# Weight stream of a hybrid decoder layer: loads of 256 KB in place of 1 MB

## The edit

A load is now half a tile: 128 rows of 2 KB, 256 KB, contiguous in memory. A slot of the ring holds one tile, filled by two loads that count on the same semaphore; there are 22 slots and 6 more, the same bytes as before. PE waits for each tile by itself, and a slot is loaded again when its one tile is done. The extra semaphores of the split first loads go; x takes four slots in place of two, in the same pieces.

```diff
-CH = 2
-SLOTS = 11
-MORE = 3
-JOIN = 39
-LOADS = ([("x", 0), ("w", 0), ("x", 1), ("w", 1), ("w", 2), ("g", 0)] + [("w", i) for i in range(3, N_ALL // CH)])
+SLOTS = 22
+MORE = 6
+JOIN = 78
+PARTS = 2
+PW = TW // PARTS
+LOADS = ([("x", 0), ("w", 0), ("x", 1), ("x", 2), ("x", 3)] + [("w", t) for t in range(1, 6)]
+         + [("g", 0), ("w", 6), ("w", 7), ("g", 1)] + [("w", t) for t in range(8, N_ALL)])
...
-        ring = sb("ring", [P, SLOTS, CH * TW])
+        ring = sb("ring", [P, SLOTS, TW])
...
-                        sp.wait_ge({"w": tile_done, "g": gwlo_ready}[held], CH * (h + 1))
+                        sp.wait_ge({"w": tile_done, "g": gwlo_ready}[held], h + 1)
                 elif slot == SLOTS:
                     sp.wait_ge(tile_done, n_lru(KC - 1) + 1)
-                sp.dma_start(slot_of(slot), src[kind][i]).then_inc(stream_loaded[slot], 16)
...
+                for i in range(PARTS):
+                    cols = slice(i * PW, (i + 1) * PW)
+                    sp.dma_start(slot_of(slot)[:, cols], src[kind][t * PARTS + i]).then_inc(stream_loaded[slot], 16)
...
             def arrived(n):
 
-                if n == 1 or n % CH == 0 or n - 1 in LRU_TILES:
-                    pe.wait_ge(*loaded("w", n))
+                pe.wait_ge(*loaded("w", n))
...
-    def pairs(t):
-        return t.reshape(-1, CH, P, TW).transpose(0, 2, 1, 3).reshape(-1, P, CH * TW)
+    def pieces(t):
+        return t.reshape(-1, P, PARTS, PW).transpose(0, 2, 1, 3).reshape(-1, P, PW)
```

More of the change, by code:

```diff
@@ L93, in n_down @@
     return n_up(s + 1) + SEG if s < NSEG - 1 else N_ALL - SEG
-LRU_TILES = [n_lru(c) for c in range(KC)]
-CH = 2
-SLOTS = 11
-MORE = 3
-JOIN = 39
-LOADS = ([("x", 0), ("w", 0), ("x", 1), ("w", 1), ("w", 2), ("g", 0)] + [("w", i) for i in range(3, N_ALL // CH)])
+SLOTS = 22
[5 more added lines that the diff above has]
+         + [("g", 0), ("w", 6), ("w", 7), ("g", 1)] + [("w", t) for t in range(8, N_ALL)])
 X_PIECES = ((0, 2), (2, 4), (4, 6), (6, 7), (7, 8))
 X_STARTS = [k0 for k0, _ in X_PIECES]
-X_OF_CHUNK = (2, 5)
-HEADS = (("w", 0), ("g", 0))
+X_OF_CHUNK = (1, 2, 3, 5)
 def slots():
@@ L131, in place @@
 def place(kind, tile):
-    slot, _, count = RING[LOADS.index((kind, tile // CH))]
-    return slot, tile % CH * TW, 16 * count
+    slot, _, count = RING[LOADS.index((kind, tile))]
+    return slot, 16 * PARTS * count
 C_CW, C_CB, C_BR, C_BI, C_LAM, C_SW, C_BM, C_LN = 0, 32, 40, 48, 56, 64, 88, 104
@@ L239, in build @@
         later = ctx.enter_context(ExitStack())
-        more = later.enter_context(nc.sbuf_tensor("more", [P, MORE, CH * TW], F32))
+        more = later.enter_context(nc.sbuf_tensor("more", [P, MORE, TW], F32))
         dev_gain = later.enter_context(nc.sbuf_tensor("dev_gain", [P, KC, N66 + 2], F32))
@@ L277, in build @@
         x_loaded = [sem(f"x_loaded{i}") for i in range(len(X_PIECES))]
-        head_loaded = [sem(f"head_loaded{i}") for i in range(len(HEADS))]
         par_loaded = sem("par_loaded")
@@ L430, in loaded @@
         def loaded(kind, t):
-            if (kind, t) in HEADS:
-                return head_loaded[HEADS.index((kind, t))], 16
-            slot, _, count = place(kind, t)
+            slot, count = place(kind, t)
             return stream_loaded[slot], count
@@ L442, in x_piece @@
             k0, k1 = X_PIECES[i]
-            slot, c0, _ = place("x", k0 // 2)
-            c0 += k0 % 2 * S
-            return slot_of(slot)[:, c0:c0 + (k1 - k0) * S]
+            c0 = k0 % 2 * S
+            return at_place("x", k0 // 2)[:, c0:c0 + (k1 - k0) * S]
         def at_place(kind, t):
-            slot, c0, _ = place(kind, t)
-            return slot_of(slot)[:, c0:c0 + TW]
+            return slot_of(place(kind, t)[0])
         block = ctx.enter_context(nc.Block())
@@ L457, in load @@
             def load(at):
-                kind, i = LOADS[at]
+                kind, t = LOADS[at]
                 slot, before, _ = RING[at]
@@ L466, in load @@
                     else:
-                        sp.wait_ge({"w": tile_done, "g": gwlo_ready}[held], CH * (h + 1))
+                        sp.wait_ge({"w": tile_done, "g": gwlo_ready}[held], h + 1)
                 elif slot == SLOTS:
                     sp.wait_ge(tile_done, n_lru(KC - 1) + 1)
-                sp.dma_start(slot_of(slot), src[kind][i]).then_inc(stream_loaded[slot], 16)
-            def load_tile(kind, t):
-                _, c0, _ = place(kind, t)
-                sp.dma_start(at_place(kind, t), src[kind][t // CH][:, c0:c0 + TW]).then_inc(loaded(kind, t)[0], 16)
+                for i in range(PARTS):
+                    cols = slice(i * PW, (i + 1) * PW)
+                    sp.dma_start(slot_of(slot)[:, cols], src[kind][t * PARTS + i]).then_inc(stream_loaded[slot], 16)
             def load_x(i):
                 k0, k1 = X_PIECES[i]
[L479 to L487, removed]
-            for at in range(len(LOADS)):
-                if LOADS[at][0] == "g":
-                    load_tile("g", 0)
-                elif LOADS[at][0] == "w" and LOADS[at][1]:
+                c0 = k0 % 2 * S
+                sp.dma_start(x_piece(i), xt[k0 // 2][:, c0:c0 + (k1 - k0) * S]).then_inc(x_loaded[i], 16)
+            for at in range(len(LOADS)):
+                kind, t = LOADS[at]
+                if kind == "x":
+                    for i, (k0, _) in enumerate(X_PIECES):
+                        if k0 // 2 == t:
+                            load_x(i)
+                    if t == 3:
+                        sp.dma_start(par[:, :], params).then_inc(par_loaded, 16)
+                else:
                     load(at)
-                    if LOADS[at - 1][0] == "g":
-                        load_tile("g", 1)
             for i in range(2):
@@ L1378, in lay_out @@
         "memn": mem.reshape(NM // P, P, D).transpose(1, 0, 2),
-        "stream": pairs(tiles),
-        "gates": np.concatenate([a["w_rgate"][0], a["w_igate"][0]], 2).transpose(1, 0, 2).reshape(1, P, CH * TW),
+        "stream": pieces(tiles),
+        "gates": pieces(np.concatenate([a["w_rgate"][0], a["w_igate"][0]], 2).transpose(1, 0, 2)
+                        .reshape(P, 2, TW).transpose(1, 0, 2)),
         "params": par,
@@ L1396, in lay_out @@
         xt = window.T.reshape(KC, P, S).transpose(1, 0, 2)
-        own = {"xt": xt.reshape(P, 2, CH * TW).transpose(1, 0, 2)}
+        own = {"xt": xt.reshape(P, 4, TW).transpose(1, 0, 2)}
         cores.append({**{k: np.ascontiguousarray(v) for k, v in own.items()}, **shared, "masks": mask})
```

## The computation

```python
def reference(x, mem, w_in, ...):
    proj = x @ w_in[l]                                   # 7 column groups of 1024
    lru_gate, lru_in, sc_b, sc_c, sc_h, g_lru, g_sc = jnp.split(proj, split_idx, axis=-1)
    u = causal_dwconv(lru_in, lru_conv_w[l]) + lru_conv_b[l]
    h = rg_lru(u, ...)                                   # linear scan over positions
    y_lru = (jax.nn.gelu(lru_gate) * h) @ w_lru_out[l]
    y_sc = (sc_b * causal_dwconv(sc_c * sc_h, sc_conv_w[l])) @ w_sc_out[l]
    merged = sigmoid(g_lru + b0) * y_lru + sigmoid(g_sc + b1) * y_sc
    x = layer_norm(DN_ALPHA * x + merged @ w_mix_out[l], ...)
    q, k, v = x @ w_q, mem @ w_k, mem @ w_v              # 4 heads, 256 memory tokens
    x = layer_norm(DN_ALPHA * x + softmax(q k^T / 16) v @ w_xo[l], ...)
    gate = causal_dwconv(x @ w_ffn_gate[l], ffn_conv_w[l]) + ffn_conv_b[l]
    ffn = (jax.nn.gelu(gate) * (x @ w_ffn_up[l])) @ w_ffn_down[l]      # width 3072
    x = layer_norm(DN_ALPHA * x + ffn, ...)
```

## The kernel as it stood

| what | before |
|---|---|
| time, median of 3 runs (lowest to highest) | 344.25 us (343.88 to 345.38) |
| profiled execution: its own time / span of its slowest core | 347.3 us / 345.2 us |
| spans of the 8 cores | 337.8 to 345.2 us |
| PE busy / VectorE busy / ScalarE busy | 281.5 us (82%) / 145.3 us (42%) / 130.0 us (38%) |
| bytes moved, mean rate | 103.82 MB, 301 GB/s |
| loads of 1,024 KB from the stream | 79 into ring, 12 into more |
| share of the chain that ended last | PE 68%, DMA 15%, issue 11%, SyncE's queue 2% |

### Profiler output for the unedited kernel

One profiled execution on the slowest core, in us unless ns is written; L12 is line 12 of the kernel. 1 busy time (PEld: TensorE's weight loads), 2 busy tenths in 40 slices (PEclk: granted clock), 3 DMA queues, 4 the chain that ended last, 5 costly groups with the idle time before them and its releaser, 6 DMA issues.

```text
span 345.2 us, 10560 instructions; the slowest of 8 cores (337.8 to 345.2 us)
## 1 busy us (share of the span) xinstructions
PE 281.5 (82%) x4836; PEld 234.3 (68%) x4836; DVE 145.3 (42%) x298; ACT 130.0 (38%) x239; POOL 13.1 (4%) x43
## 2 busy tenths in 40 slices
PE   6774989999797999458786869797687999979862
PEld 6563878888686988458675869797566567647330
DVE  2634458877575785822057123310444021121215
ACT  2614656866565576600117111212145131121300
POOL 0060000000000000000020000000120000000000
PEclk9896999999898999998899889899999999999968
DMA  7999999999999989999999999829999999999901
GB/s 166 346 267 346 337 330 344 335 324 340 340 332 336 291 284 252 304 341 343 327 347 333 346 325 349 285 62 322 293 322 328 341 345 336 349 339 338 349 9 30
DMA packets 15500, 103.82 MB, mean 301 GB/s; under 512 B 1760, under 2 KB 1888, under 8 KB 3552
## 3 DMA queue, kind: packets, MB, share of 16 engines
q1 hardware_dynamic: 14704, 100.00, 87.8%
q10 hardware_dynamic: 752, 3.15, 2.8%
HBM read 102.88 MB, written 0.26 MB: 299 GB/s over the span
## 4 chain that ended last, share of the span: by engine, by line
PE 68%; DMA 15%; issue 11%; SPq 2%; DVE 2%; ACT 1%; DVEq 0%
PE ps L515 35%; DMA ring<-in_stream 15%; PE ps L529 7%; PE ps L530 7%; PE ps L531 7%; PE ps L726 5%; PE ps L708 4%; PE ps L719 1%; SPq L480 1%; PE ps L606 1%; SPq L475 1%; SPq L470 1%; PE ps L756 0%; DVE stats L1251 0%; DVE act L1259 0%
## 5 line engine op out<-in xcount | busy, mean ns | idle before, releaser
L515 PE MATMUL ps<-act,ring 128*64 128x68 f32 x1728 | 60.7, 233 | 20.4 <-issue 20.0
L515 PEld LDWEIGHTS ps<-act,ring 128*64 128x64 f32 x1728 | 58.2, 146 | 23.3 <-issue 22.4
L515 PE MATMUL ps<-xw,ring 128*64 128x68 f32 x1536 | 49.0, 225 | 9.1 <-DMA ring<-in_stream 4.6
L515 PEld LDWEIGHTS ps<-xw,ring 128*64 128x64 f32 x1536 | 47.2, 139 | 12.5 <-DMA ring<-in_stream 7.6
L529 PE MATMUL ps<-x_hi,lw_hi 128*128 128x512 f32 x64 | 26.3, 410 | 3.7 <-DVE lw_lo L1010 3.7
L531 PE MATMUL ps<-x_hi,lw_lo 128*128 128x512 f32 x64 | 25.9, 405 | 0.0
L530 PE MATMUL ps<-x_lo,lw_hi 128*128 128x512 f32 x64 | 25.9, 404 | 0.0
L726 PE MATMUL ps<-ring,hf 128*64 128x256 f32 (+1 forms) x120 | 22.0, 504 | 4.2 <-DMA ring<-in_stream 4.2
L1042 DVE SCALAR_TENSOR_TENSOR u<-ps,par,u 128x511 f32<-128x511 f32 (+2 forms) x24 | 18.0, 749 | 13.9 <-ACT u L865 13.3
L515 PE MATMUL ps<-act,more 128*64 128x68 f32 x448 | 17.1, 237 | 7.6 <-issue 7.6
L708 PE MATMUL ps<-ring,act 128*64 128x512 f32 x88 | 20.6, 593 | 1.9 <-issue 1.9
(11 more groups left out here) (194 smaller groups left out, 434.1 us busy)
## 6 DMA issues: line engine op xcount, KB each, us to landing
ring<-in_stream SPq DMA_DIRECT2D x79, 1024.0 KB, 20.9
more<-in_stream SPq DMA_DIRECT2D x12, 1024.0 KB, 16.9
ring<-in_xt SPq DMA_DIRECT2D x3, 512.0 KB, 8.8
ring<-in_stream SPq DMA_DIRECT2D x2, 512.0 KB, 9.3
ring<-in_gates SPq DMA_DIRECT2D x2, 512.0 KB, 21.7
mem_t<-in_memt ACTq DMA_DIRECT2D x1, 1024.0 KB, 12.0
mem_n<-in_memn ACTq DMA_DIRECT2D x1, 1024.0 KB, 17.8
mask<-in_masks ACTq DMA_DIRECT2D x1, 512.5 KB, 11.3
```

Of the source, the lines that this page charges most:

```text
L515: ins = mm(o[c:c + COLS], w[:, c:c + COLS], rhs, start=first, stop=last)
```

## Measured

Change in run time: +2.5%.

The changed kernel took 353.91 us, median of 4 runs (352.92 to 355.05), against 344.81 us for the kernel before: a ratio of 1.0253, 95% interval 1.0204 to 1.0301. It is slower, and above the range that was given. On the chips of the experiments one die often ran at a lower granted clock than the other, so beside the medians the text gives the mean span of the cores of those dies whose four cores were all granted over 0.9 ("on undisturbed dies"); for the kernel before that is 337.7 us on the first of these chips and 338.5 us on the second.

A forecast was written before the change was run, and what follows sets the result against it. The prediction took the weight stream, at 334 GB/s, for the bound. Gains of 1.5, 0.5 and 0.5 us, about 2.5 us, against a 0.3 us packet charge, led to a forecast of 342.0 us, between 337 and 351.

The forecast's parts named there:

- The bound: From 60 to 110 us the weight stream bounds the kernel: DMA engines busy 1.00 of the time at 334 GB/s.
- little cost in packets of 2 KB: In the weight stream, 2 KB packets would cost little, judged from 347 GB/s at 3.2 KB each; charged 0.3 us.
- both stretches: Engines idle where the ring is full: 2.8 us within 110 to 138 us, 6.9 us within 224 to 235 us.
- The gain that was forecast, 2.5 us: Using and refilling each tile without its pair would save about 2.5 us, at PE's waits and the ring's releases.
- an earlier end of PE's first long wait: PE, held until 30.8 us by a two-tile load of which it needs the first, starts some 1.5 us earlier.
- an earlier restart after the attention: After the second idle stretch, around 226.7 us, the stream restarts 0.5 us earlier, PE taking 0.48 us a tile.
- the other releases: Ring slots released tile by tile elsewhere may bring some 0.5 us more.
- four issues fit into the time of 1 MB: On SyncE, four issues of 0.74 us take 2.96 us against 3.14 us in which 1 MB streams: just enough.
- The prediction's strongest way to a slower kernel: SyncE issues take 0.80 us under load and pace the stream: about 350 us; slower by over 0.5% had 0.28.

## Review

### Why the prediction was wrong

**The main cause.** The DMA engines bound the kernel, and a run of 2 KB costs them more time per byte than one of 8 KB. With nothing changed in the kernel before but the runs, from 8 KB to 2 KB, and the order in memory that goes with them, the stream fell from 334 to 317 GB/s, and the cores' spans rose by 10.3 us (337.7 to 348.0 us; spans in this part are means over the cores of dies with a granted clock over 0.9, against the kernel before on the same chip). With runs of 4 KB in place of 2 KB in the new kernel, so that one load of a tile brings its even partitions and the other its odd ones, it went as fast as the kernel before (ratio 0.9992, interval 0.9932 to 1.0052, where the new kernel had 1.0253). Loads of 256 KB, 22 slots and waits tile by tile were all still there.

**The bound was right.** The prediction took the stream for the bound. After the change the engines are busy all of 60 to 110 us at 310 GB/s, and the last wait in the chain is for a load of the stream in both kernels. These are that wait and PE's last products with the stream's tiles on the slowest core (start us, us, what), two lines before and two after:

```profile
300.74 29.70 DMA ring<-in_stream
330.58 6.25 PE ps L726 x24
...
326.89 10.45 DMA ring<-in_stream
337.48 5.14 PE ps L714 x24
```

**The step that failed: "little cost in packets of 2 KB", charged with 0.3 us.** It measured 9 to 10 us: 10.3 us in the ring of pairs, and 9.0 us in the ring of single tiles with one load per tile (337.3 us with runs of 4 KB, 346.3 us with 2 KB). The prediction took 347 GB/s at a mean of 3.2 KB a packet from the window of 8.6 to 17 us, and compared it with 334 GB/s at 7.3 KB from 60 to 110 us. The window beside it in the same trace of the kernel before, with the columns stretch, length, busy time of five engines, PEclk, DMA share and GB/s, shows how little such a rate says:

```profile
8.60:17.00 8.40, 5.95 (x19) 4.74 (x20) 5.50 (x9) 5.22 (x10) 0.53 (x3) 0.80 0.98 347
17.00:25.00 8.00, 6.51 (x166) 5.72 (x165) 2.94 (x4) 1.64 (x3) 5.47 (x23) 1.00 0.98 265
```

Both have engines busy 0.98 of the time. The second has no packet of 2 KB at all and longer packets in the mean (5.1 KB, from the line below), and yet the lower rate:

```profile
DMA packets 417, 2.12 MB, mean 265 GB/s; under 512 B 41, under 2 KB 41, under 8 KB 278
```

What differs is how many packets take far longer than the median. In the packet records of this core the 130 packets of 8 KB from 8.6 to 17 us took 316 ns in the mean, the 2,026 from 60 to 110 us 391 ns, and the 138 from 17 to 25 us 426 ns, at medians of 309 to 315 ns. So the early rate was high because few of its packets were long, and not because small ones are cheap: in that same window 2 KB took 141 ns as a packet of its own, 81 ns within a packet of 4 KB and 79 ns within one of 8 KB (means). What makes some packets long is in no record here.

The steady price was in the records too: in the kernel before, over all cores, the median packet took 9 ns for 4 bytes, 42 ns for 928 bytes, 84 ns for 2 KB, 159 ns for 4 KB and 309 ns for 8 KB. That is 9 ns for any packet and 75 ns for each 2 KB. Four packets of 2 KB take 336 ns in place of 309. With the long ones among them the means are 415 (four of 103.7 ns, after) and 391 ns (before), 6% more. The increments of four times as many loads add 4,432 packets of 9 ns, 2.5 us on 16 engines. An engine had 316.2 us of packets before and 333.7 us after. The Trainium skill, "DMA: Bandwidth & Descriptors", section Specifications, puts the smallest transfer that runs at line rate at 512 bytes. By that rule 2 KB would be free; this trace does not agree, for 2 KB takes 84 ns where a quarter of the 8 KB packet is 77 ns.

**Why 17.5 us more work for the engines cost 9 us.** The engines were idle for 24.0 us of the median span before, and for 15.1 us after. Most of the difference lies around the attention on the memory, where the full ring had held the loads back. From 200 to 260 us the DMA share was 0.86 to 0.98 on the eight cores before (median 0.91, so 5.4 us idle); after it is 0.94 on one core and 1.00 or 1.01 on the others. From 110 to 138 us it was 0.90 to 1.00, and is 1.00 to 1.02. The prediction read both stretches off core 6, where they are the longest. Core 6 before, core 0 after, and core 0 of the ring of pairs with runs of 2 KB:

```profile
200.00:260.00 60.00, 48.01 (x915) 44.39 (x911) 14.89 (x43) 12.77 (x34) 3.65 (x7) 0.94 0.86 280
...
200.00:260.00 60.00, 48.13 (x922) 43.83 (x922) 15.09 (x44) 13.44 (x36) 3.64 (x7) 0.97 1.01 326
...
200.00:260.00 60.00, 49.04 (x916) 44.69 (x915) 14.95 (x43) 12.85 (x35) 3.65 (x7) 0.94 0.99 315
```

Most of that is no merit of the finer ring: in the ring of pairs with runs of 2 KB the share is 0.99 to 1.02 on six cores, and 0.96 and 0.93 on two. The reading that fits is that a slower stream seldom gets far enough ahead of PE to be stopped there. Shares of 1.01 also mean that packet records overlap a little, which makes the 15.1 us some 3 us too small (an estimate: 0.01 of some 300 us in which the share is that high).

**The gain that was forecast, 2.5 us.** It was put together from an earlier end of PE's first long wait (1.5 us), an earlier restart after the attention (0.5 us) and the other releases (0.5 us). The first of these happened: that wait ended at 28.60 us in place of 30.87 us, now that PE waits for one tile in place of two, and the idle stretches shrink. But, by the reading above, an earlier release is worth something only where PE holds up the stream, and the slower stream left fewer such places. With one load of 512 KB per tile and runs of 4 KB the ring of single tiles took 337.3 us against 338.5 us for the kernel before on the same chip, though its packets take 319.1 us on an engine in place of 316.2. That is 1.2 us there, and 0.4 us on another chip: the runs do not settle how much of the 2.5 us the ring gives.

**Issues.** That four issues fit into the time of 1 MB was right: with 368 loads in place of 93 the engines were busy all the time from 60 to 110 us. Not free, though: with runs of 4 KB, two loads per tile took 339.7 us and one load 337.3 us. The prediction's strongest way to a slower kernel was SyncE falling behind, at about 350 us. The kernel did come out slower, but not by that way: all 368 loads with longer runs cost no time that could be measured against the kernel before.

### What to carry to other kernels

Where the trace shows the DMA engines busy all the time, count packets as well as bytes: read the median duration of each packet size from the records, take the difference per byte, and multiply it by the whole stream. That is an estimate of the engines' extra work, and the kernel's loss can be smaller: here the medians give 27 ns for each of 11,648 packets of 8 KB, 19.7 us on 16 engines, where the packets took 17.5 us more and the kernel lost 9 us, because the engines had idled before. A rate from a short window of mixed transfers is no price for a packet size; add the windows beside it first. If smaller loads are wanted for a finer ring, cut them so that the contiguous runs stay long, for it was the run of 2 KB and not the load of 256 KB that lost the 9 us.

### What was not expected of the hardware

A load into the upper or lower 64 partitions alone is slow. With the same loads of 256 KB and runs of 4 KB, dividing a tile into partitions 0 to 63 and 64 to 127 gave 427.6 us, and into even and odd partitions 347.4 us. The median packet took 246 ns in the one and 159 ns in the other, the 4-byte increments 13 and 9 ns, and the stream ran at 261 GB/s (core 5, 60 to 110 us) against 327. A load took 20.5 us from issue to landing there, where the loads of even and odd partitions took 13.2 us, so loads of both halves stood in the queue together; whether their packets were ever moved side by side is in no record. The Trainium skill, "SBUF — State Buffer", section "Door 1: The DMA port swizzle (why `[64,N]` ≈ `[32,N]`)", says that partitions 0 to 63 reach only 8 of the memory's 16 ports for DMA, and 64 to 127 the other 8. The two runs agree with it; the ports themselves are in no trace here.
